# State-space scan on one core: cumulative sums as rounded single-pass products, and one mask product for four heads

## The diff under test

`ident`, the triangles and the masks are copied once to fp32r tiles, and `dta` is split into a rounded high part and a rounded rest. Each cumulative sum becomes two fp32r products (high, low) in place of one fp32 product. The masks of the four heads of a bank become one fp32r product of 512 columns that opens the bank, ahead of the sums. The new tiles lie in the arena behind `state`; copies and split are done by VectorE in `ssd_gates`. `ssd_prepare`, ScalarE, VectorE and the outputs of the scan are as before.

```diff
+        scan_at = [SS.at]
+
+        def scan_part(name, *shape):
+            at = arena_at + 4 * scan_at[0]
+            scan_at[0] += int(np.prod(shape))
+            assert scan_at[0] <= ARENA
+            return sb(name, [P, *shape], F32R, at=at)
+
+        ident_r = scan_part("ident_r", P)
+        tri_r = scan_part("tri_r", 2, P)
+        mask_r = scan_part("mask_r", 2, P)
+        dta_high = scan_part("dta_high", ST, 32)
+        dta_low = scan_part("dta_low", ST, 32)
...
                     dve.tensor_tensor(gate_x, gate_x, gate_bias[:, :].unsqueeze(1).broadcast_to([P, ST, 64]), ALU.add).then_inc(dve_step.sem, 1)
+                    dve.tensor_copy(ident_r[:, :], ident)
+                    for d in range(2):
+                        dve.tensor_copy(tri_r[:, d, :], tri[d])
+                        dve.tensor_copy(mask_r[:, d, :], tri_mask[d])
                     dve.wait_ge(act_step.sem, act_step.at(2))
...
+                    link(dve.tensor_copy(dta_high[:, :, :], dta[:, :, :]))
+                    dve.tensor_tensor(dta_low[:, :, :], dta[:, :, :], dta_high[:, :, :], ALU.subtract)
...
                             b0 = 3 * (i % 2)
+
+                            def spread_sums(bank, d, m, start, stop):
+                                hh = d * SSD_HEADS + 4 * q + m
+                                for v in (dta_high, dta_low):
+                                    mm = pe.matmul(ps[:, bank, m * P:(m + 1) * P], v[:, t, hh:hh + 1].broadcast_to([P, P]), tri_r[:, d, :],
+                                                   start=start and v is dta_high, stop=stop and v is dta_low)
+                                return mm
+
                             for d in range(2):
+                                pe.matmul(ps[:, b0 + d, :], ident_r[:, :], mask_r[:, d, :].unsqueeze(1).broadcast_to([P, 4, P]), start=True, stop=False)
                                 for m in range(4):
-                                    hh = d * SSD_HEADS + 4 * q + m
-                                    o = m * P
-                                    pe.matmul(ps[:, b0 + d, o:o + P], dta[:, t, hh:hh + 1].broadcast_to([P, P]), tri[d], start=True, stop=False)
-                                    pe.matmul(ps[:, b0 + d, o:o + P], ident, tri_mask[d], start=False, stop=True)
-                            d = 0 if t == 1 else 1
+                                    spread_sums(b0 + d, d, m, False, m == 3)
                             for m in range(4):
-                                hh = d * SSD_HEADS + 4 * q + m
-                                mm = pe.matmul(ps[:, b0 + 2, m * P:(m + 1) * P], dta[:, t, hh:hh + 1].broadcast_to([P, P]), tri[d],
-                                               start=True, stop=True)
+                                mm = spread_sums(b0 + 2, 0 if t == 1 else 1, m, True, True)
                             mm.then_inc(pe_step.sem, 1)
```

More of the change, by code:

```diff
@@ L190, in two_blocks @@
         wl = [sb(f"wl{i}", [P, HALF], F32R) for i in range(2)]
+        arena_at = place[0]
         arena = sb("arena", [P, ARENA])
```

## The computation

```
cs = jnp.cumsum((dt * a).reshape(bsz, c, l, g, e), axis=2)
decay = jnp.exp(jnp.where(_lower_tri(l), cs_t[..., :, None] - cs_t[..., None, :], -jnp.inf))
cb = jnp.einsum('bclgn,bcsgn->bgcls', cm, bm)
y = jnp.einsum('bgecls,bcsgep->bclgep', cb[:, :, None] * decay, xdt)
...
y = y + jnp.einsum('bclgn,cbgepn->bclgep', cm, h_prev) * jnp.exp(cs)[..., None]
```

## The kernel as it stood

| what | value |
|---|---|
| median time of 3 runs | 3060.27 us |
| profiled execution, its own time / its span | 3062.88 us / 3061.0 us |
| TensorE busy, whole span | 2780.4 us (91%) |
| scan stage, from its first product to its last VectorE result | 2154.2 to 2210.6 us |
| time from one unit to the next, steady part of the scan | 6.39 us |
| granted clock, 2154 to 2206 us | 1.00 |
| wait of TensorE for VectorE ahead of outputs (L2532), whole scan | 3.3 us in 2 waits, the longest 3.0 us |
| `ssd_gates`: VectorE idle from its first operation until ScalarE is done | 2.19 us |
| `ssd_gates`: its small VectorE operations | 0.19 to 0.29 us each |

### Profiler output for the unedited kernel

One profiled execution on the slowest core, in us unless ns is written; L12 is line 12 of the kernel. 1 busy time (PEld: TensorE's weight loads), 2 busy tenths in 40 slices (PEclk: granted clock), 3 DMA queues, 4 the chain that ended last, 5 costly groups with the idle time before them and its releaser, 6 DMA issues. The chain is left out here.

```text
span 3061.0 us, 40121 instructions
## 1 busy us (share of the span) xinstructions
PE 2780.4 (91%) x16888; PEld 2356.8 (77%) x16888; DVE 1342.7 (44%) x1618; ACT 1176.4 (38%) x1581; POOL 85.5 (3%) x118
## 2 busy tenths in 40 slices
PE   5899998998999997999989899798896999777998
PEld 3677786875677785887868799798765899777998
DVE  3122236464222235222365644455445575444664
ACT  3122225444222225222254544343324464333653
POOL 3000000000000003000000000000000000000000
PEclk8899999999999998999999899899967899878899
DMA  8666321203566223232222355354000454331452
GB/s 278 197 206 206 145 95 63 77 29 103 185 212 213 101 98 86 82 110 82 96 83 62 105 165 177 115 190 142 1 1 28 138 190 154 117 106 56 138 171 104
DMA packets 277180, 375.54 MB, mean 123 GB/s; under 512 B 11020, under 2 KB 232696, under 8 KB 276912
## 3 DMA queue, kind: packets, MB, share of 16 engines
q1 hardware_dynamic: 228288, 300.56, 29.3%
q10 hardware_dynamic: 46576, 69.26, 6.7%
q0 software_dynamic: 2176, 3.67, 0.8%
HBM read 372.33 MB, written 1.16 MB: 122 GB/s over the span
## 5 line engine op out<-in xcount | busy, mean ns | idle before, releaser
L452 PE MATMUL ps<-uh,wh 128*128 128x256 f32 (+1 forms) x4224 | 1415.7, 335 | 70.7 <-DVE ul L816 31.0
L453 PE MATMUL ps<-ul,wh 128*128 128x256 f32 (+1 forms) x4224 | 1400.0, 331 | 0.0
L454 PE MATMUL ps<-uh,wl 128*128 128x256 f32 (+1 forms) x4224 | 1398.4, 331 | 0.0
L452 PEld LDWEIGHTS ps<-uh,wh 128*128 128x128 f32 x4224 | 813.5, 193 | 188.6 <-issue 82.3
L443 DVE TENSOR_TENSOR wl<-ring,wh 128x2048 fp32r<-128x2048 f32 x212 | 482.2, 2274 | 941.5 <-ACT wh L438 834.4
L454 PEld LDWEIGHTS ps<-uh,wl 128*128 128x128 f32 x4224 | 813.4, 193 | 72.8
L453 PEld LDWEIGHTS ps<-ul,wh 128*128 128x128 f32 x4224 | 814.0, 193 | 69.6 <-issue 0.7
L438 ACT ACTIVATE wh<-ring 128x2048 fp32r<-128x2048 f32 x156 | 298.4, 1913 | 803.7 <-PE ps L454 737.3
L1059 DVE TENSOR_TENSOR wl<-ring,wh 128x2048 fp32r<-128x2048 f32 x66 | 151.3, 2292 | 334.0 <-ACT uh L1077 296.9
L1056 ACT ACTIVATE wh<-ring 128x2048 fp32r<-128x2048 f32 x66 | 126.3, 1914 | 350.1 <-PE ps L454 350.1
L966 POOL TENSOR_TENSOR h<-h,arena 128x256 f32<-128x256 f32 (+1 forms) x40 | 43.7, 1093 | 2825.0 <-DVE arena L954 1441.4
(11 more groups left out here) (295 smaller groups left out, 2288.5 us busy)
## 6 DMA issues: line engine op xcount, KB each, us to landing
ring<-in_ffn_wi_dram SPq DMA_DIRECT2D x88, 1024.0 KB, 7.7
arena<-in_w_ada_dram ACTq DMA_DIRECT2D x42, 1536.0 KB, 6.6
ring<-in_ffn_w_up_dram SPq DMA_DIRECT2D x44, 1024.0 KB, 7.2
ring<-in_ffn_wo_dram SPq DMA_DIRECT2D x20, 2048.0 KB, 7.9
ring<-in_ab_w_in_dram SPq DMA_DIRECT2D x13, 2048.0 KB, 7.8
ring<-in_ffn_w_down_dram SPq DMA_DIRECT2D x10, 2048.0 KB, 7.8
ring<-in_c_w_in_dram SPq DMA_DIRECT2D x6, 2048.0 KB, 8.0
ring<-in_w_in_dram SPq DMA_DIRECT2D x20, 512.0 KB, 6.0
```

The lines of the kernel that those rows point to most:

```text
L452: pe.matmul(to, sh, mh, start=start and n == 0, stop=False)
L453: pe.matmul(to, sh, ml, start=False, stop=False)
L454: mm = pe.matmul(to, sl, mh, start=False, stop=stop and last)
```

## On the chip

New time over old: 0.9973, so close to no change.

The changed kernel takes 3053.52 us (median of 11 runs, 3044.84 to 3056.44) against 3060.49 us before (11 runs, 3055.54 to 3063.17). The ratio is 0.9973 with a 95% interval of 0.9964 to 0.9982: faster by 0.27%.

The account below looks back on a forecast made before the run. TensorE was taken to bound the scan, a unit falling from 6.39 to about 5.0 us. Seven units' worth, 9.8 us, against 0.4 us for the dta split gave 9.4 us less: 3051 us, range 3047 to 3066 us.

Parts of the forecast that it names:

- the clock: Scan: second rival, clock falling to 1.2 GHz, units near 10 us, about 3085 us; called unlikely; 0.20 for slower in all.
- two unit times: Scan, TensorE: 4.66 us of sums plus 1.73 us before; sums with start 3.2 us, unit about 5.0 us after.
- The step that carried the forecast: Scan sums: fp32r products with full 128x128 weights cost 0.11 us at 128 columns as at 64, taken for the weight load.
- The rival that narrow rounded products stream at a quarter of the rate: Scan sums: 128 columns take 0.213 us, sums 1.1 us more per unit, 3069 us; 0.20 for slower in all.
- The gate stage: Gate stage, VectorE: five copies fit into its wait of 2.19 us; the split of dta adds 0.4 us.
- the forecast 9.8 us: Scan: seven units' worth of gain, as the first outputs' wait for VectorE grows by the second unit's 1.3 us saving.
- 1.4 us per unit is about all that can be had: Scan: the 5.0 us unit just meets the other loop, VectorE ending 4.75 us after a unit's sums, before its outputs.

## Review

### Why the prediction was right, and where it was not

The forecast was 9.4 us less than 3060.27 us, 3051 us; the medians are 7.0 us apart and the ratio of 0.9973 stands for 8.3 us with an interval of 5.5 to 11.0 us. The direction, the range and nearly all terms held; the clock did not. The prediction's two unit times each leave out 0.1 us: 20 x 0.223 and a start of 0.1 are 4.56 us and not 4.66, and 3.2 + 1.73 is 4.9 us and not 5.0. The traces have this 0.1 us in both kernels, between a unit's last sum and its outputs, so the difference of 1.4 us per unit stands, measured as 1.38.

**The main cause of the gain is the masks, and neither rounding nor merging alone gives all of it.** In the scan TensorE is the bound, and its eight fp32 mask products of 128 columns took 0.223 us each, 1.79 us of a unit's 6.39 us. As two rounded products of 512 columns they take about 0.45 us, and the unit takes 5.01 us. With the masks changed alone, the sums left in fp32, the kernel took 3049.5 us, 0.9961 of before (0.9947 to 0.9974), with a unit of 5.06 us. With the masks merged but not rounded a unit stayed at 6.32 us; with the masks rounded but one for each head it was 5.50 us. Merged and rounded it was 5.06 us.

**The cumulative sums, the larger part of the diff, bring nothing.** With high and low sums alone and the masks as before the kernel took 3060.1 us, 0.9997 of before (0.9988 to 1.0006). One fp32 product of 128 columns cost 0.223 us; a high and a low one cost 0.11 us each. The prediction had put this into its sum (24 x 0.11 against 12 x 0.223, 2.6 to 2.7 us both) but spoke of twenty products together, so that it did not say which of them paid.

**The step that carried the forecast held: a rounded product with full 128x128 weights costs 0.11 us whether it streams 32, 64 or 128 columns.** At full clock the kernel before had products of 32 and of 64 columns that start 0.112 us apart; the changed kernel's 128-column sums start 0.11 us apart. A product of 256 columns cost 0.12 us in the same row of products. The Trainium skill, in "TensorE: Matmul & The Clock Gate", section "LDWEIGHTS (loading the stationary operand)", gives the load as the number of weight columns divided by 1.2 in nanoseconds, which is 107 ns for 128 columns; the traces agree at full clock, with 0.11 us. The outputs, with 64 weight columns, start 0.05 to 0.06 us apart, which agrees as well, although they also go to two halves of the array in turn. The rival that narrow rounded products stream at a quarter of the rate, 0.213 us for 128 columns and 3069 us in all, is refuted by the same starts.

**The gate stage went as forecast.** The five copies ran inside VectorE's wait, which shrank from 2.19 to 1.51 us; the split of `dta` made the stage 0.36 us longer, forecast 0.4 us.

**The clock was the term that was missed.** The prediction had every unit at full clock and held a fall in the scan to be unlikely. Steady units did run at full clock, but the first outputs did not. TensorE reaches them sooner now and waits 1.6 us for VectorE in place of 0.3 us; the granted clock fell during that wait (0.70 from 2159.5 to 2160 us) and was 0.50 for the three microseconds behind it, and the outputs took 3.14 us in place of 1.73 us, 1.4 us of the forecast 9.8 us.

The clock also fell behind the 3.0 us wait ahead of the last outputs, and it had done so in the kernel before, which the prediction left out too. From the start of the last outputs to the last VectorE result it took 3.76 us before and 3.28 us after, 0.5 us less. But in the changed kernel the low clock lasted on: the first products of the next stage had a granted clock of 0.50 where before they had 1.00, and that stage took 0.8 us longer. Seven units' worth of 1.38 us, 9.7 us, less 1.4 and plus 0.5 us are the 8.7 us by which the scan is shorter; with 0.2 us saved ahead of it, the gate stage's 0.36 us and the 0.8 us these are the 7.65 us that the whole stretch lost, in one profiled execution of each.

What made the clock fall is not settled. Ahead of the first outputs it stayed at 1.00 behind waits of 1.6 us (masks merged and rounded, sums in fp32) and 1.2 us (rounded masks one for each head, sums in fp32), and it fell with rounded masks and rounded sums, at waits of 1.6 us and, without the low products, 2.9 us. Rounded sums alone do not explain the falls: behind the 3.0 us wait ahead of the last outputs it fell in the kernel before and in the one with merged fp32 masks, which have no rounded product in the scan, and it stayed at 1.00 with either form of rounded masks and fp32 sums; without the low products it stayed at 1.00 behind a last wait of 1.9 us. This is one profile of each kernel, and an accident of when the wait fell isn't excluded. With the masks alone changed, where the clock stayed up at both ends, the profiled scan took 45.8 us against 47.7 us with the whole change and the next stage 9.5 us against 10.3 us. The medians, 3049.5 us and 3053.5 us, point the same way; their ratios to before overlap.

**One step was wrong without harm: that 1.4 us per unit is about all that can be had.** The prediction compared the 4.75 us that ScalarE and VectorE need behind a unit's sums with the unit's 5.0 us. But TensorE builds one unit's sums while the others work on the one before, so the loop closes only over two units: 4.8 us, then 1.73 us of outputs, then the sums of the unit after next. Without the low products, whose rounding is then not made good, the sums fell to 1.8 us, so that the loop adds up to 8.3 us; two units took 8.48 us, 4.24 us each, with a wait for VectorE ahead of every second unit's outputs; the kernel took 3043.7 us, 9.8 us below the whole change. The 5.0 us unit is near that limit, as the prediction said: VectorE is done 0.26 us before the outputs start. But the limit comes down with the sums, by half of what they lose, and so 1.4 us was not all that could be had.

### What to carry to other kernels

Count TensorE's work in instruction slots of the larger of weight load and stream: in a row of products with 128 weight columns of four bytes the slot was 0.11 us here, whether 32, 64 or 128 columns streamed, so two rounded products of 128 columns buy nothing over one fp32 product (0.223 us), while products whose rounding does not matter, as those of a mask, and which share their weights, fall to a quarter (1.79 to 0.45 us per unit) when they are rounded and merged up to a whole bank. Where two engines hand banks back and forth with two sets, take the loop over two units before calling it the limit, and look at the first and the last unit by themselves, as the wait ahead of the first outputs grew here from 0.3 to 1.6 us.

### What the runs showed of the hardware that was not expected

The granted clock fell to 1.2 GHz, 0.61 in the mean of 4 us, at a wait of only 1.6 us at the start of the scan. It did so in both kernels with rounded masks and rounded sums (waits of 1.6 and 2.9 us) and in neither of the two with rounded masks and fp32 sums (waits of 1.6 and 1.2 us, window at 1.00); at the end of the scan it fell behind a wait of 3.0 us in the kernel before as well (0.66 in the mean of 5 us). In a stretch of products of 64 columns ahead of the scan it was at 0.50 with TensorE busy throughout. There products with full 128x128 weights started 0.213 us apart, at full clock 0.112 us.

A rounded mask product of 512 columns holds up the next product for 0.28 us, and the first sum behind it is followed by the next after 0.05 to 0.06 us in place of 0.11 us, so that mask and first sum together take 0.33 us.
